# Column halves for the first layer's last down matrices, and a new order of evacuations and row sums, in a two-layer hybrid trunk

### Which function is being tuned?

```python
for l in range(DEPTH):                       # DEPTH = 2
    last = l == DEPTH - 1
    h = modulate(x, norm1_g[l], sh1, s1)     # RMS norm, scale, shift; hc for the context
    hc = modulate(xc, norm1_g[l], csh1, cs1)
    y, yc = token_mixers(h, hc, l, not last, p)
    x = x + g1 * y
    if not last:
        xc = xc + cg1 * yc
        hc2 = modulate(xc, norm2_g[l], csh2, cs2)
        xc = xc + cg2 * hier_moe(hc2, ..., w1[l], w3[l], w2[l])
    h2 = modulate(x, norm2_g[l], sh2, s2)
    x = x + g2 * hier_moe(h2, ..., w1[l], w3[l], w2[l])
```

```python
def expert_block(args):                      # inside hier_moe: rows of one expert
    xblk, e = args
    u = jax.nn.silu(xblk @ w1[e]) * (xblk @ w3[e])
    return u @ w2[e]                         # w1, w3: 1024x512, w2: 512x1024
# y[token] = sum over its two experts of weight * row
```

### Which lines change?

Three things, all in the last pair of the first layer. SyncE issues both experts' w2 as four loads of 512 columns (first columns of the big one, of the small one, then second columns of each), one behind the other, and no longer waits for the stores of the pair before; TensorE's low half waits for a new semaphore that counts the first two, and its high half for the last two. ScalarE evacuates the high half ahead of its first two scalings, which stood before it. VectorE evacuates the low half and the side rows ahead of both sums of gathered rows, which stood before and between them.

```diff
+        first_columns = sem("first_columns")
...
+        def column_half(ap, half):
+
+            return ap.rearrange("p (k n) -> p k n", k=4)[:, :, 512 * half:512 * half + 512]
...
                         sp.wait_ge(last_reader("w2", l), PAIRS - 1)
-                        sp.dma_start(at["w2"][0], w2[l, big]).then_inc(at["w2"][1], 16)
-                        sp.wait_ge(y_stored, 16 * (PAIRS - 1))
-                        sp.wait_ge(side_y_stored, 64 * (PAIRS - 1))
-                        sp.dma_start(odd_at["w2"], w2[l, small]).then_inc(odd_landed["w2"], 16)
+                        for half, signals in ((0, (first_columns, first_columns)), (1, (at["w2"][1], odd_landed["w2"]))):
+                            for to, expert, signal in zip((at["w2"][0], odd_at["w2"]), (big, small), signals):
+                                sp.dma_start(column_half(to, half), column_half(w2[l, expert], half)).then_inc(signal, 16)
...
                     def down(e):
                         pe.wait_ge(uT_ready, base + e + 1)
-                        weights_landed("w2", e)
+                        in_halves = side and e == PAIRS - 1
+                        if in_halves:
+                            pe.wait_ge(first_columns, 32)
+                        else:
+                            weights_landed("w2", e)
...
                         last_columns_landed(e, last_high)
+                        if in_halves:
+                            weights_landed("w2", e)
                         both_halves(high_bank, uT, even[1::2], odd[1::2]).then_inc(down_high, 1)
...
                         side_up_part_of(PAIRS - 1)
-                        early_scaling((0, 1))
                         last_result()
-                        early_scaling((2, 3))
+                        early_scaling(range(TILES))
...
                         side_hidden(e)
-                        link(early(0))
                         result(e)
                         side_turned_back(e)
-                        link(early(1))
                         v.wait_ge(side_down_done, e + 1)
                         v.wait_ge(side_y_stored, e * 64)
                         v.tensor_copy(side_y, ps[:, 7, :]).then_inc(side_y_ready, 1)
+                        link(early(0))
+                        link(early(1))
```

### What did one profiled run look like?

The page is one execution under the profiler, slowest core; times in us unless marked ns, Lnnn a source line. Parts: engine busy times, 40 slices in busy tenths (PEclk is TensorE's granted clock), DMA queues, the critical chain, the costliest instruction groups (busy, mean ns, idle before and its releaser), DMA issues. The chain is left out here.

```text
span 1475.2 us, 17012 instructions
## 1 busy us (share of the span) xinstructions
PE 1391.8 (94%) x6138; PEld 714.4 (48%) x6138; DVE 793.0 (54%) x1763; ACT 275.5 (19%) x569; POOL 163.5 (11%) x149
## 2 busy tenths in 40 slices
PE   6999999999999999899898989989999999999888
PEld 3444554444444444633333335766787855333332
DVE  3396776687675859544111228888687615111111
ACT  3211101333332300410100112211243202000000
POOL 0000110011121210021111120001011200111100
PEclk9999999999999999999989999999999999999999
DMA  9610124322223343789999994516444786999996
GB/s 385 252 57 29 57 86 143 119 110 94 107 91 123 134 171 120 308 331 417 425 421 424 424 370 164 205 58 251 168 175 176 280 317 265 420 411 412 423 414 235
DMA packets 49553, 353.06 MB, mean 239 GB/s; under 512 B 6400, under 2 KB 7552, under 8 KB 22336
## 3 DMA queue, kind: packets, MB, share of 16 engines
q1 hardware_dynamic: 41792, 330.79, 56.7%
q0 software_dynamic: 4464, 13.32, 2.4%
q10 hardware_dynamic: 3216, 7.87, 1.4%
HBM read 342.96 MB, written 8.99 MB: 239 GB/s over the span
## 5 line engine op out<-in xcount | busy, mean ns | idle before, releaser
L1338 PE MATMUL ps<-hT,ring 128*128 128x512 f32 (+1 forms) x1344 | 450.6, 489 | 1.4 <-ACT hT L1969 1.1
L1338 PEld LDWEIGHTS ps<-hT,ring 128*128 128x128 f32 x1344 | 252.8, 190 | 182.2 <-issue 159.2
L1661 PE MATMUL ps<-ring,m 128*64 128x512 f32 x616 | 282.7, 612 | 28.5 <-DMA hT<-w 16.4
L2568 DVE SCALAR_TENSOR_TENSOR spare<-ring,crow 128x1024 bf16<-128x1024 f32 x128 | 179.9, 1406 | 4.4
L1661 PEld LDWEIGHTS ps<-ring,m 128*64 128x64 f32 x616 | 83.1, 140 | 200.5 <-issue 194.6
L1351 PE MATMUL ps<-ring,hT 128*128 128x512 f32 (+1 forms) x352 | 126.8, 520 | 0.0
L2279 POOL TENSOR_TENSOR wide<-wide,gates 128x512 f32<-128x512 f32 (+1 forms) x48 | 77.7, 1619 | 422.4 <-DVE gates L2750 422.4
L1663 PE MATMUL ps<-n_,m 128*64 128x512 f32 x224 | 100.0, 595 | 0.0
L1663 PE MATMUL ps<-hT,m 128*64 128x512 f32 x208 | 99.7, 636 | 0.0
L1663 PE MATMUL ps<-wide,m 128*64 128x512 f32 x208 | 95.4, 606 | 0.0
L1439 PE MATMUL ps<-yT,ring 128*128 128x512 f32 (+1 forms) x256 | 93.9, 489 | 1.3 <-ACT yT L2110 1.3
(11 more groups left out here) (461 smaller groups left out, 1590.9 us busy)
## 6 DMA issues: line engine op xcount, KB each, us to landing
ring<-w SPq DMA_DIRECT2D x38, 2048.0 KB, 16.4
ring<-win SPq DMA_DIRECT2D x52, 1024.0 KB, 5.2
ring<-wmod SPq DMA_DIRECT2D x48, 1024.0 KB, 5.1
n_<-w SPq DMA_DIRECT2D x13, 2048.0 KB, 19.2
hT<-w SPq DMA_DIRECT2D x13, 2048.0 KB, 20.6
wide<-w SPq DMA_DIRECT2D x12, 2048.0 KB, 20.7
ring<-wbr SPq DMA_DIRECT2D x8, 1024.0 KB, 5.2
ring<-wout SPq DMA_DIRECT2D x4, 2048.0 KB, 7.9
```

Source lines behind the costliest of these rows:

```text
L1338: last = pe.matmul(b[:, 0:W], w[:, k, jj * P:(jj + 1) * P], hT[:, k, 0:W], start=(k == 0), stop=(k == KD - 1))
L1661: pe.matmul(ps[0:HALF, bnk, :], left[:, k, 0:HALF], even[k], start=(k == 0), stop=(k == n_k - 1), skip_group_check=True)
L2568: last = v.scalar_tensor_tensor(out=spare[:, 0, :].bitcast(BF16), in0=chunk3(cn, 2)[:, block_ % 2, :], scalar=0.5, in1=crow[:, s, :], op0= ...
```

### What were the times without the change?

| | |
|---|---|
| median of three runs | 1477.78 us |
| the profiled execution | 1476.89 us, span 1475.2 us |
| TensorE busy | 1391.8 us (94%) |
| VectorE busy | 793.0 us (54%) |
| ScalarE busy | 275.5 us (19%) |
| DMA over the span | 353.06 MB, mean 239 GB/s |
| mean granted clock of TensorE | 0.984 |

### What was expected?

Bound by a chain of waits through TensorE, VectorE and ScalarE: 4.8 us for VectorE's later gates plus 1.7 us of clock, 6.5 us on 1476.89 us, and 0.89 us to the median, gave 1484 us; range 1478.5 to 1487 us.

### Did it help?

Slower: a run takes 0.53% more time than it did.

The changed kernel took 1487.27 us (median of eight runs, 1483.16 to 1491.81); the kernel before, run beside it, 1478.93 us (eight runs, 1477.42 to 1482.84). The ratio is 1.0053, with an interval of 1.004 to 1.0067; times the 1477.78 us known ahead, that is 1485.6 us. The change makes the kernel slower by 6 to 8 us. The profiled execution is the fastest of the eight: 1483.16 us, span 1481.4 us, 6.27 us above the profiled one of before.

What follows compares the result with a forecast made beforehand.

Steps and rivals of the forecast that it cites:

- What lies ahead of the low half stays as it was: Last pair up to the low half, times of before kept: w3 done about 868.0 us, TensorE free at 879.40 us.
- The sum: The forecast's added-up times for the last pair: 4.8 us on VectorE plus 1.7 us of clock, 6.5 us slower.
- The low half starts without a wait: TensorE's low half: first halves of w2 there about 873.6 us, start at 879.40 us, 2.33 us earlier.
- The stores end sooner, and so the gathers start sooner: DMA queues: stores end about 868.8 us instead of 872.9, first gather issued about 869.6 us, its data at 874.0 us.
- The second halves take turns with the gathers: DMA ahead of the high half: one packet each, w2 at 0.13 MB a us, high half at 887.0 us, 3.8 us wait.
- VectorE's order costs, since both sums stand behind the side copy: VectorE behind the side copy: 7.66 us of sums delay the mix gates, second update ends at 906.3 us, 4.8 us later.
- the two signs that the prediction named for being wrong: VectorE idle between side copy and second update, or TensorE without a wait for weights after 868 us; no size given.
- The clock: TensorE behind the gap ahead of the high half: lower level for 3.4 us, costing 1.7 us on the side product.
- rival B: Clock also falls in the gap before the transposes, up to 1.7 us more: 1486.0 us, slower beyond doubt; chance 0.25.
- the forecast A: Main case: late second halves, sums behind the side copy, one clock fall; 6.5 us slower, 1482 to 1486 us; chance 0.42.
- A shift at 905 us reaches the end undiminished: Chain from the transposes at 905.09 us to the end: nothing starts at a fixed time, so the whole shift carries through.

Runs made afterwards that it cites:

- e8: The changed kernel run again unaltered, beside the other variants; 1484.94 us, ratio 1.0045 to the kernel before.
- e3: The changed kernel with GpSimd's gathers held back until both experts' w2 have landed; 1478.83 us, ratio 0.9999 to the kernel before.
- e2: The kernel before with only the new order of VectorE and ScalarE, w2 loads whole and waits kept; 1483.82 us, ratio 1.003.
- e1: The changed kernel with VectorE's and ScalarE's order of before, so column halves and their loads alone; 1480.62 us, ratio 1.001.
- e5: The changed kernel with both sums put ahead of the side copy and ScalarE's first two scalings ahead of its high copy; 1480.01 us, ratio 1.0005.
- e9: The kernel before without SyncE's two waits for stores, w2 loaded whole, the same kernel as e4 run again; ratio 1.0 (0.9988 to 1.0012).
- e10: e9 with four unread identity products ahead of TensorE's wait for the small expert's w3 in the last pair; 1476.5 us, ratio 0.9987.
- e4: The kernel before without SyncE's two waits for stores, w2 loaded whole, nothing else changed; ratio 0.9991 (0.9977 to 1.0004).
- e7: The changed kernel with unread identity products on TensorE, four ahead of the wait for second halves, eight behind the third mix; 1481.03 us, ratio 1.0019.

### Why was the prediction right, and where it was not?

The sign and the size came out: 1484 us was predicted, 1485.6 is the ratio times the median known ahead, inside the range; the raw median of the second set, 1487.27 us, lies 0.27 above its upper end. The ratio, 0.53% slower, lies at the bound of half a per cent that the prediction had set between no change and slower, and its interval on both sides of it.

*What lies ahead of the low half stays as it was.* The prediction took this from the trace of before without saying so, and it missed. The sum had the up product wait for w3 until 868.03 us, 11.43 us after the issue, and kept the low clock behind it. In the changed kernel it starts at 867.59 us, 8.75 us after the issue, without a wait and at full clock (e8 has no wait either). The low half therefore starts 18.35 us after the issue, where the sum had 22.80. No run shows that the change did this. TensorE came to the last pair late, by the low clock in pair 6, and found w3 there; from pair 6 the up product starts at 30.59 us, against 30.85 before. So a low clock that the sum had behind the up product stood ahead of the issue instead.

*The low half starts without a wait.* Right.

*The stores end sooner, and so the gathers start sooner.* Right in kind: the first gather is issued 10.69 us after the issue, against 13.0 forecast and 17.10 before (at 869.53 us, where the sum had 869.6), and its data moves 4.35 us behind it (4.4 were taken).

*The second halves take turns with the gathers.* Right, and shown by e3, where the wait goes with the gathers. The Trainium skill's rule (DMA: Bandwidth & Descriptors, "Queues, rings and completion order") of whole packets of 9 to 17 descriptors between turns is not what these queues did: 64 packets of 2 KB stand beside 66 of the gathers in one us, 73 beside 75 in the next. Long turns of engines that are out of step could give that too, but the counts are as even in 0.15 us, from the gathers' first data on: 11 beside 10 from 873.9 us, 10 beside 10 from 874.2, 11 beside 9 from 874.5. The measurement decides. The size missed: the high half starts 26.99 us after the issue, not 30.4, near the early end of 26.6. When the gathers' data began to move, 0.89 MB of w2 was left and not 1.95; the difference is about what w2 moves in the 2.7 us by which w3 was out of its way earlier after the issue (2.7 x 0.39 = 1.05 MB, an estimate). The rest moved at 0.08 MB a us, not at the 0.13 of the sum. The wait was still 4.72 us and not 3.8, since TensorE arrived 4.45 us earlier too.

*VectorE's order costs, since both sums stand behind the side copy.* Right, and shown from both sides: e2 has the loss without the halves, e1 and e5 have the halves without the loss. The term of the sum (4.8 us to the second update, 6.5 with the clock) measured 4.0 with the clock after the issue and 6.4 from pair 6, the two sides of the first step. In e2, whose first step is that of before, it is 5.6 us without a gap ahead of the high half. Of the two signs that the prediction named for being wrong, one came in a small way: VectorE has 0.44 us of idle time between the side copy and the second update, but of its own queue.

*The clock.* It fell behind the high half's gap, as taken; 4.7 us at the lower level instead of 3.4, so about 2.3 us instead of 1.7. It fell at the transposes as well, which was rival B: 1.41 us more. The mechanism that happened is B's (1486.0 us), with a chance of 0.25, and not that of the forecast A. That A's 6.5 us are near the 5.4 us of the stretch is partly luck, two misses that cancel: the early up product was not in the sum, and neither were B's 1.4 us. From pair 6 the update ends 6.43 us later, nearer still to 6.5, and that is luck too: 2.42 us of it were lost ahead of everything that the sum is made of.

*A shift at 905 us reaches the end undiminished.* It holds far into the second layer, and not to the end. In the profiled pair the second evacuation is 7.66 us later than before (916.70 against 909.04), and so is a load of SyncE near 1280 us (1288.13 against 1280.47); the spans differ by 6.2 us. The medians differ by 8.3 and 6.2 us. In e9 a gain of 3.3 us in the stretch does not show in the median. Where the clock falls differs between executions of one kernel (its mean from 800 to 815 us is 1.00 in the changed kernel and 0.89 in e8), and e10 shows a fall that was avoided at one gap and came at another; whether that explains the rest was not shown.

### What carries over to other kernels?

Splitting a load changes what runs beside it. With column halves the stores ended sooner and let the gathers go 10.69 us after the issue; with whole rows started as early (e4) it was 17.70 us, and the gathers met next to nothing of the load. Ask what the gathers will do to the second part of the load before splitting it. On an engine that works in order, put a sum that has its inputs into the wait ahead of the copy, not behind it: the copy frees TensorE, but the sum then stands between TensorE's result and the gates. A gap removed on one engine is worth its own length only if the next engine in line was not as full, so read both timelines at the same place.

### What did the hardware show that was not expected?

A low clock in one place took away a wait in another. TensorE's wait for the last w3 load was 2.17 to 2.22 us in the four kernels with whole w2 loads and a wait there (before, e2, e4, e9), and 0 to 1.91 us in the six with column halves. The load itself was not sooner: counted from the issue of the small expert's w1, ahead of it in SyncE's queue, the up product that waits for it starts after 31.76 to 33.27 us in the four and after 33.31 to 33.95 us in the column kernels that wait (e1, e3, e5, e7). TensorE was later in those, by its clock in pair 6.

The time from GpSimd's issue of the first gather to its first data was 4.31 to 4.40 us in the seven kernels where weights moved beside it all that time (before, e2 and those with column halves, without e3), and 1.63 to 1.64 us in e3, e4, e9 and e10, where the load of w2 had ended or was ending. What makes the difference was not tested.

The clock behind gaps of like length differed. Ahead of pair 6's up product, gaps of 2.99 to 3.70 us were followed by the lower level in the six kernels with column halves, and gaps of 3.16 and 3.34 us in before and e10 were not. The gap of 3.38 us before the transposes was followed by the lower level in e1, e5 and e10 and not in before, e4 and e9. All four gaps of 8.8 us (changed, e8, e2, e3) were followed by it, with 5.21 to 5.60 us for the transposes.

SyncE's third and fourth column load took 2.46 and 3.85 us to issue, where a whole load took 0.33 us; e1's took 3.99 and 3.55; the prediction had 0.33 us for each. Nothing on SyncE was late for it here, as its next load waits for the gathers.
